# Two queues and finer first pieces for x and the first weight unit

### What does this kernel compute?

```python
def rms_norm(x, g):
    x32 = x.astype(jnp.float32)
    y = x32 * lax.rsqrt(jnp.mean(x32 * x32, axis=-1, keepdims=True) + NORM_EPS)
    return (y * g.astype(jnp.float32)).astype(x.dtype)

def first_block(x, norm_in_g, w_in, ...):
    h = x
    xn = rms_norm(h, norm_in_g)
    proj = jnp.einsum('btd,de->bte', xn, w_in).astype(f32)
    q, k, v, g_ret, x_lru, g_lru = jnp.split(proj, IN_SPLITS, axis=-1)
    ...
def reference(x, ...):
    x = first_block(x, ...)
    x = second_block(x, ...)
    return third_block(x, ...)
```

### Which lines change?

x comes through SP's queue alone, in five pieces of 1, 1, 2, 2 and 2 blocks. The first weight unit comes through ACT's queue in the same five pieces, behind the gains and ahead of the common constants. PE no longer waits for the constants ahead of the first unit; it does so ahead of the norm's products. Three semaphores of later stages are merged into others at the same time.

```diff
-FIRST_PARTS = ("first_part0", "first_part1", "first_part2", "unit_loaded0")
+FIRST_PARTS = {0: "first_part0", 1: "first_part1", 2: "first_part2", 4: "first_part3", 6: "unit_loaded0"}
+X_PARTS = {0: "x_loaded0", 1: "x_loaded1", 2: "x_loaded2", 4: "x_loaded3", 6: "x_loaded4"}
...
     for k in range(KB):
-        if n == 0 and k % 2 == 0:
-            pe.wait_ge(c.S[FIRST_PARTS[k // 2]], 16)
+        if n == 0 and k in FIRST_PARTS:
+            pe.wait_ge(c.S[FIRST_PARTS[k]], 16)
         pe.wait_ge(sem, v + k + 1)
...
     first_unit(c, pe, n0, q0, c.xg, c.S["xg_ready"], 8 * GAINED.index(k))
+    if k == "b1_in":
+        pe.wait_ge(c.S["common_loaded"], 16)
     rms_tensor(c, pe, NK[k])
...
-    pe.wait_ge(S["common_loaded"], 16)
     norm_units(c, pe, "b1_xlru", "b1_in")
...
-    for b in range(4):
-        dve.wait_ge(S[f"x_loaded{b}"], 16)
-        gain_blocks(c, b, lambda m: ("norm_in_g", m), c.h)
-        if b > 1:
-            add_squares(c, dve, NK["b1_in"], b - 1)
+    for m in range(KB):
+        if m in X_PARTS:
+            dve.wait_ge(S[X_PARTS[m]], 16)
+        v.tensor_scalar(c.xg[:, m, :], c.h[:, m, :], c.p("norm_in_g", m), None, ALU.mult).then_inc(S["xg_ready"], 1)
+        if m in (5, 7):
+            add_squares(c, dve, NK["b1_in"], m // 2 - 1)
     add_squares(c, dve, NK["b1_in"], 3)
...
-        nc.scalar.activation(conv_bank(c, 3), ffn_view(c, i)[0], ACT.Copy).then_inc(S["b2_kept"], 1)
+        nc.scalar.activation(conv_bank(c, 3), ffn_view(c, i)[0], ACT.Copy).then_inc(S["kept"], 1)
...
-        dve.wait_ge(S["b2_half"], i + 1)
+        dve.wait_ge(S["vector_step"], ch.n)
...
-                               op0=ALU.add, op1=ALU.mult).then_inc(S["b2_half"], 1)
+                               op0=ALU.add, op1=ALU.mult).then_inc(S["vector_step"], 1)
+        ch.n += 1
...
-        nc.scalar.activation(c.ps[:, p % 4, :], gm_pair(c, p), ACT.Copy).then_inc(S["gm_kept"], 1)
+        nc.scalar.activation(c.ps[:, p % 4, :], gm_pair(c, p), ACT.Copy).then_inc(S["kept"], 1)
...
         @block.sync
         def _(sp):
-            for i in range(4):
-                sp.dma_start(c.h[:, 2 * i:2 * i + 2, :], x[:, 2 * i:2 * i + 2, :]).then_inc(S[f"x_loaded{i}"], 16)
-                sp.dma_start(c.ring[:, 0, 512 * i:512 * i + 512], stream[0, :, 512 * i:512 * i + 512])\
-                    .then_inc(S[FIRST_PARTS[i]], 16)
+            for m, end in zip(X_PARTS, (1, 2, 4, 6, 8)):
+                sp.dma_start(c.h[:, m:end, :], x[:, m:end, :]).then_inc(S[X_PARTS[m]], 16)
             sp.dma_start(c.ring[:, 1, :], stream[1]).then_inc(S["unit_loaded1"], 16)
...
         @block.scalar
         def _(act):
             act.dma_start(c.par[:, 0:8], params[:, 0:8]).then_inc(S["gain_loaded"], 16)
+            for k, end in zip(FIRST_PARTS, (1, 2, 4, 6, 8)):
+                act.dma_start(c.ring[:, 0, T * k:T * end], stream[0, :, T * k:T * end]).then_inc(S[FIRST_PARTS[k]], 16)
             act.dma_start(c.con[:, 0:N_COMMON], consts[:, 0:N_COMMON]).then_inc(S["common_loaded"], 16)
             act.wait_ge(S["b1_pad"], 1)
             nc.scalar.activation(c.std[:, 0:1], c.eps[:, 0:1], ACT.Sqrt).then_inc(S["std_tried"], 1)
             for b in range(4):
-                act.wait_ge(S[f"x_loaded{b}"], 16)
+                act.wait_ge(S[f"x_loaded{b + 1}"], 16)
+                if b == 0:
+                    act.wait_ge(S["x_loaded0"], 16)
                 squares(c, NK["b1_in"], b, c.h)
```

More of the change, by code:

```diff
@@ L1775, in spread_hidden @@
         dve.wait_ge(S["spread"], k + 1)
-        dve.wait_ge(S["b2_kept"], i + 1)
+        dve.wait_ge(S["kept"], i + 1)
         y4, k4, yt4 = (t.rearrange("p (a t) -> p a t", a=4) for t in (ffn_view(c, i)[0], kept, ffn_view(c, i)[1]))
@@ L2193, in spread @@
         k = 4 + 3 * p
-        dve.wait_ge(S["gm_kept"], p + 1)
+        dve.wait_ge(S["kept"], FFI + p + 1)
         dve.wait_ge(S["gm_y"], p + 1)
```

### Where does the old version spend its time?

The page is one execution under the profiler, slowest core; times in us unless marked ns, Lnnn a source line. Parts: engine busy times, 40 slices in busy tenths (PEclk is TensorE's granted clock), DMA queues, the critical chain, the costliest instruction groups (busy, mean ns, idle before and its releaser), DMA issues.

```text
span 2002.5 us, 40509 instructions
## 1 busy us (share of the span) xinstructions
PE 1984.2 (99%) x17378; PEld 1891.2 (94%) x17378; DVE 1118.5 (56%) x1958; ACT 418.0 (21%) x895; POOL 1125.5 (56%) x856
## 2 busy tenths in 40 slices
PE   9999999999999999999999999999999999999998
PEld 8998888999999999878889999999999999999998
DVE  7866045666436773438765567526761463556742
ACT  1353112233203001034322310011001231220011
POOL 1810003688875888200004578886888677548884
PEclk9999999999999999899999999999999999999999
DMA  8463443444444444433003344444444544434441
GB/s 324 169 174 139 160 159 136 169 169 169 169 161 155 169 169 169 159 123 126 4 16 137 124 169 169 169 169 165 169 170 169 194 168 148 147 127 169 169 169 64
DMA packets 44652, 307.98 MB, mean 154 GB/s; under 512 B 5384, under 2 KB 5640, under 8 KB 8640
## 3 DMA queue, kind: packets, MB, share of 16 engines
q1 hardware_dynamic: 41184, 291.77, 40.6%
q0 software_dynamic: 2144, 7.58, 1.4%
q10 hardware_dynamic: 1152, 6.10, 0.8%
HBM read 302.80 MB, written 2.62 MB: 153 GB/s over the span
## 4 chain that ended last, share of the span: by engine, by line
PE 97%; DVE 2%; issue 0%; ACT 0%; DVEq 0%
PE ps L630 65%; PE ps L254 12%; PE ps L316 5%; PE ps L274 3%; PE ps L289 1%; PE ps L1889 1%; PE ps L334 1%; PE ps L251 1%; PE ps L2539 1%; PE ps L2547 1%; PE ps L2533 1%; PE ps L1864 1%; PE ps L406 0%; PE ps L979 0%; PE ps L2555 0%
## 5 line engine op out<-in xcount | busy, mean ns | idle before, releaser
L630 PE MATMUL ps<-sb_work,sb_ring 128*128 128x128 f32 x4160 | 499.6, 275 | 0.3 <-DVE sb_work L2190 0.3
L630 PEld LDWEIGHTS ps<-sb_work,sb_ring 128*128 128x128 f32 x4160 | 481.8, 192 | 1.0 <-issue 0.5
L587 POOL TENSOR_TENSOR sb_table<-sb_ring 128x512 f32<-128x512 f32 x138 | 177.1, 1283 | 341.2 <-PE ps L630 204.0
L630 PE MATMUL ps<-sb_work,sb_table 128*128 128x128 f32 x2336 | 296.8, 275 | 0.0
L590 POOL TENSOR_TENSOR sb_ring<-sb_ring 128x512 f32<-128x512 f32 x209 | 288.5, 1380 | 0.0
L630 PEld LDWEIGHTS ps<-sb_work,sb_table 128*128 128x128 f32 x2336 | 278.5, 192 | 0.0
L589 POOL TENSOR_TENSOR sb_table<-sb_table,sb_ring 128x512 f32<-128x512 f32 x138 | 192.9, 1398 | 10.8
L630 PE MATMUL ps<-sb_xn,sb_ring 128*128 128x128 f32 x1600 | 195.1, 275 | 0.0
L630 PEld LDWEIGHTS ps<-sb_xn,sb_ring 128*128 128x128 f32 x1600 | 187.5, 192 | 0.7
L592 POOL TENSOR_TENSOR sb_table<-sb_ring,sb_table 128x512 f32<-128x512 f32 x138 | 184.4, 1336 | 0.0
L587 POOL TENSOR_TENSOR sb_pad<-sb_ring 128x512 f32<-128x512 f32 x66 | 84.4, 1279 | 134.8 <-PE ps L630 110.9
(11 more groups left out here) (465 smaller groups left out, 3091.4 us busy)
## 6 DMA issues: line engine op xcount, KB each, us to landing
sb_ring<-stream SPq DMA_DIRECT2D x275, 1024.0 KB, 4.8
sb_table<-decay ACTq DMA_DIRECT2D x2, 768.0 KB, 20.5
bias_rows<-sb_relg POOLq DMA_DIRECT2D x1, 1536.0 KB, 35.3
sb_con<-consts ACTq DMA_DIRECT2D x1, 1216.0 KB, 9.9
sb_table<-lora POOLq DMA_DIRECT2D x1, 1152.0 KB, 6.6
sb_h<-x SPq DMA_DIRECT2D x4, 256.0 KB, 4.8
sb_ring<-stream SPq DMA_DIRECT2D x4, 256.0 KB, 5.3
sb_work<-gates ACTq DMA_DIRECT2D x1, 1024.0 KB, 15.9
```

The source lines that it names most:

```text
L587: v.tensor_tensor(s[:, 0], a[1][0], a[1][1], ALU.add).then_inc(S["fw_ready"], 1)
L630: ins = mm(fast_bank(c, g, b)[:, i * P:i * P + P], *(sides[::-1] if token_major else sides), start=first and i == 0 and j == 0, stop=last ...
```

### What were the times without the change?

| | |
|---|---|
| time, median of 3 runs | 2007.31 us (2005.32 to 2007.93) |
| profiled execution, its time | 2004.31 us |
| profiled execution, its span | 2002.5 us |
| PE busy | 1984.2 us (99%) |
| PEld busy | 1891.2 us (94%) |
| DVE, ACT, POOL busy | 1118.5, 418.0, 1125.5 us |
| chain that ended last, by engine | PE 97%, DVE 2% |
| DMA in the whole span | 307.98 MB, mean 154 GB/s |

### Faster or slower?

About level: a run takes 0.18% more time than it did.

The kernel after takes 2009.93 us (median of 12 runs, 2007.51 to 2012.7), the kernel before 2006.13 us beside it (12 runs, 2004.82 to 2007.93). The ratio is 1.0018, 95% interval 1.0011 to 1.0025, some 3.6 us (the medians lie 3.8 us apart). The forecast was 2006.9 us, with 2009.0 as its upper end; it had started from 2007.3 us, the median of three runs of the kernel before.

A forecast was written before the change was run, and what follows sets the result against it. The prediction took TensorE (PE), working 1984.2 of 2002.5 us, to bound the kernel. From 2007.3 us it took 0.3 us for the constants' wait, giving 2007.0 us; it forecast 2006.9 us, range 2004.2 to 2009.0.

The forecast's parts named there:

- the overlap of the loads: Start: the same 2 MB move through already full DMA engines, so both halves, x and first unit, land about when they did.
- margin of 0.7 us for the last quarter: First unit: last quarter of weights wanted at about 10.7 us, landed by 10.04 us, some 0.7 us before needed.
- The prediction's own way to slower: Start: x's queue, going on to 1 MB units, starves the weights' queue; last quarter at 14.9 us, wait 4.2 us, 2011.5 us.
- Slower by over 0.2%: Whole kernel: the outcome class of a time over 0.2% slower than before, given chance 0.03.
- the class that got 94: Whole kernel: time within 0.2% of the kernel before, chance 0.94.
- The constants: Start: they now land behind the first unit, before the norm's products need them at 12.5 us.
- the forecast 0.3 us: Before the first unit: PE's weight load idles 0.31 us for the constants; the moved wait removes at most 0.3 us.
- the merged semaphores: Later stages: merging them puts no new wait on the path.

### Why was the prediction wrong?

**The cause.** The change is slower because the first unit's weights went into a queue of their own, beside the queue of x, which goes on to whole weight units. With x and the weights both in quarters, one queue gave 2004.83 us and two queues 2006.99 us (ten runs each, 2002.95 to 2005.88 and 2005.36 to 2008.20); in their traces the second unit started at 14.07 and 16.85 us. With the finer pieces it started at 14.81 us from one queue and at 17.54 us from two. So in the traces the second queue costs 2.7 to 2.8 us and the finer pieces 0.7 us, which is no more than single traces scatter. Against the kernel before (13.36 us) the change starts the second unit 4.18 us later; the remaining 0.7 us lies within that scatter too: the kernel with neither part started at 14.07 us, in an execution 1.05 us above its median, and took the time of the kernel before (ratio 0.9999).

**Where the second queue's 2.8 us come from.** From 9 to 12 us both queues moved 171 packets, but 0.92 MB of units and x and 0.29 MB of the weights in demand. When, with quarters, the next five units were put behind the weights in the same queue, the last quarter landed at 11.8 us in place of 13.7, and the second unit started at 15.27 us in place of 16.85: by these two traces 1.6 of the 2.8 us are the units' turns. The time did not fall with it (2007.04 us), since the large constants, now behind the units, took 24.0 us to land in place of 12.1 and PE waited 1.8 us later on. In the change itself, holding the second unit back until the first was in moved the last quarter from 14.3 to 11.2 us. The Trainium skill, page "DMA: Bandwidth & Descriptors", section "Queues, rings and completion order", has each DMA engine go round the queues that hold work, packet by packet; the equal counts here agree. The Trainium skill says on the same page, under "Issuing engines are not separate DMA queues", that issuing from several engines saves only time of issue; here the trace shows no gain in what is moved, 426 GB/s from two queues where one had moved 434, and from 5 to 8 us a loss, 241 where one had moved 353.

**What stays open.** The other 1.2 us are there with nothing but x and the parameters in the other queue: the second quarter of weights came at 9.32 us, when PE had been idle for 1.32 us. Nor did the third block's weights come sooner in the change with the second unit held back (9.89 us, 9.45 without), and the wait for them, 1.94 us, is the longest of the change. From 5 to 8 us the kernels with two queues moved 241 to 281 GB/s, the one with quarters in one queue 386, the kernel before 353 and the one with finer pieces in one queue 295. Why the packets then took longer was not found; rows of equal size in both queues did not cure it (last quarter at 13.6 us).

**The step that failed** was the overlap of the loads: that the same 2 MB move through DMA engines that are already full, and that both halves should so land about when they did. It failed twice. The 2 MB no longer came first: a unit that had lain behind the weights in one queue now ran beside them. And from 5 to 8 us the engines moved less, 241 GB/s in place of 353. The last quarter landed at 14.3 us, 4.1 us later than in the trace before, and PE's weight loads sat idle for 4.50 us in place of 0.31. The prediction had asked only when the last quarter is wanted; the first and longest wait was for the third block's weights. Its margin of 0.7 us for the last quarter was read off the old order, and the 10.04 us that it rests on is how long POOL had waited, not when the quarter landed: that was 10.2 us, a margin of 0.5.

**The prediction's own way to slower** was that the queue of the weights is starved by the other one: two whole units ahead of the last quarter would put it at 14.9 us, cause a wait of 4.2 us, and put the end at 2011.5 us. It landed at 14.3 us and the time was 2009.93 us. The starving was real, as the landing at 11.2 us with the second unit held back shows, but that the wait came out so near (4.50 - 0.31 = 4.19 us) is in part luck: of the 4.50 us, 1.94 fell on the third block and 0.81 on the constants, which this way did not count, 1.56 on the quarter before the last and only 0.19 on the last. Slower by over 0.2% was given 3 chances in 100; the measured 0.18% lies just inside the class that got 94. The trace of the kernel before could not settle it, since only one queue was busy there from 6 to 13 us; a chance that small had no row behind it.

**The constants** were to land behind the first unit but before they are needed. They landed last of the queue, and PE's weight load waited 0.81 us more for them, with its chain running through their transfer of 13.08 us.

**What held.** The wait for the constants ahead of the first unit was worth little: with quarters in one queue, the moved wait left the time where it was (ratio 0.9999, 0.9990 to 1.0009), which cannot tell the forecast 0.3 us from nothing. Only the kernel with finer pieces in one queue started the first unit early, at 5.30 us against 5.70, and it then waited 1.59 us for the third block. Small pieces take as long to issue as large ones, so the third block's weights were issued at 3.09 us instead of 2.14; they also took 5.7 us to land in place of 4.7. No cost of the merged semaphores showed. Nor does the loss seem to come from further on: in the profile after, PE falls back by some 2 us more between 960 and 1040 us, in waits for issue (8.9 us, 6.3 before). But these waits came to 5.9 to 8.9 us in the eight traces, and to 8.6 in the kernel with finer pieces in one queue, whose execution took 2005.93 us; and the medians differ by 3.8 us, about what the start alone explains.

### What carries over to other kernels?

A queue sets an order: data that is wanted first belongs ahead of the bulk in the same queue, for a second queue gave it no more bandwidth here (426 against 434 GB/s, and less at the start) and let the bulk run beside it. Before moving a load, list what will be in flight on every queue until it must land, and its row size, not only the sum of bytes. Ask for every piece when it is wanted, not only for the last. Where engines run without a gap, finer first pieces must pay for their extra issues (0.48 us each here) out of the slack of the piece behind them.

### What did the runs show of the hardware that was not expected?

- Two busy queues took turns by packet, not by byte, from 9 to 12 us: 171 and 171 packets, 0.92 and 0.29 MB. It was not so throughout: held back and issued at 11.21 us, a unit of 8 KB rows got 2 packets through between 14 and 15 us, where ACT's large constants got 53 (0.02 and 0.40 MB); from 17 to 18 us both queues had 20. Why the unit began so late is not shown.
- Two queues together moved less than one at the start: 241 to 281 GB/s from 5 to 8 us, where one queue with quarters had moved 353 and 386.
- A landing is set by the last packets of a piece. With equal rows in both queues, ACT's queue had all but 0.04 MB through by 12 us, and the last quarter landed at 13.6 us.
- After an idle stretch of 2.33 us, PE was granted 0.50 to 0.51 of its clock, the 1.2 GHz level, for about 3 us (with rows of equal size in both queues), and 24 instructions took 6.96 us in place of 5.45; after stops of 1.53 and 1.16 us in the kernel after, the granted clock stayed at 1.00.
